# Every other pair of experts in blocks of 32 slots on four column groups, three pairs of expert weights held, the 32 pairs written out

## The diff under test

The pairs take turns: every even pair comes from the half of the experts with fewer tokens (pair 0, experts 0 and 1, is even too), every odd one from the other half. Even pairs are worked in blocks of 32 slots for each expert. Their gathered tokens are laid out twice in the 128 columns, and the products run on four column groups: of the gate and up products two groups take half of the contraction each and VectorE adds the halves; of the down products two groups take one half of the output columns each, and the scatter writes half rows. Weights of three pairs are held, and the room for the third comes from buffers that are no longer used by then (the tail's vectors are loaded later for it). The loops over pairs are written out. Outside of the experts, the small transfers of ScalarE are issued by GpSimd, two of the four copies of the first modulation rows go to VectorE, and the first piece of w_in is loaded in two halves.

```diff
 PAIRS = E // 2
+LCAP = 32
+MAXL = -(-N // LCAP)
+SETS = 3
...
+    posm = sb("posm", [P, 3, E + 2])
+    w_hl = sb("w_hl", [P, 3, 4, E + 2], F32R)
+    iota = sb("iota", [P, MAXB * CAP])
+    table = sb("table", [1, 2 * PAIRS + E + 2], I32)
     h2hl = sb("h2hl", [P, 5, KC, P], F32R)
     base_tok = sb_at("base_tok", [P, 3, D], F32, place["at"] - 4 * 5 * D)
-    gt2B = sb_at("gt2B", [P, 2, D], F32, RING + 8192 * NSLOT + 4 * KC * N)
...
+    xgL = sb("xgL", [P, KC // 2, 2, 2 * LCAP])
+    upper_k = sb("upper_k", [2 * LCAP, 2 * DE])
+    sums = sb("sums", [2 * LCAP, 2 * DE])
     silg = sb("silg", [P, DE])
...
+    TURNS, SPREAD = 5, 3
+    assert E - EARLY == 4 * TURNS * SPREAD
     FIRST_KEY = (N + 1) * E
 
...
     def pair_blocks(eng, b):
 
         b = num(eng, b)
...
-            sp.dma_start(dst, src).then_inc(ring_in[slots_of[n][0]], 16)
+            if n == FIRST_WIN:
+                for q in range(2):
+                    sp.dma_start(dst[:, :, 256 * q:256 * q + 256], src[:, :, 256 * q:256 * q + 256]).then_inc(ring_in[slots_of[n][q]], 16)
+            else:
+                sp.dma_start(dst, src).then_inc(ring_in[slots_of[n][0]], 16)
...
-                sp.dma_start(expert_w[u][:, q, :], src).then_inc(ring_in[3 * u + q], 16)
+                landed = ring_in[3 * u + q] if u < 4 else s["third_dn" if q == 2 else "third_gu"]
+                sp.dma_start(expert_w[u][:, q, :], src).then_inc(landed, 16)
...
+        sp.wait_ge(s["gt2_out"], 32)
+        sp.wait_ge(s["fin_ok"], KC)
         sp.wait_ge(s["table_ok"], 1)
-        with sp.Fori(1, PAIRS // 2) as it:
...
+        for x in range(2):
+            expert(4 + x, expert_at(sp, 4 + x, E - 1), GATE_UP + DOWN)
+
+        def next_pair(b, u):
+
+            further, first = pair_blocks(sp, b - SETS)
+            done = sp.snap(first + further + 1)
+            ab = [expert_at(sp, b * 2 + x, E - 1) for x in range(2)]
+            sp.wait_ge(s["pgu_ps"], done)
+            for x in range(2):
+                expert(2 * u + x, ab[x], GATE_UP)
+            sp.wait_ge(s["yd_ps"], done)
+            for x in range(2):
+                expert(2 * u + x, ab[x], DOWN)
+
+        with sp.Fori(1, PAIRS // SETS) as it:
+            for u in range(SETS):
+                next_pair(it * SETS + u, u)
+        for b in range(PAIRS // SETS * SETS, PAIRS):
+            next_pair(b, b % SETS)
+        further, first = pair_blocks(sp, PAIRS // SETS * SETS - 1)
+        sp.wait_ge(s["yd_ps"], sp.snap(first + further + 1))
+        for g in range(2):
+            sp.dma_start(gt2B[:, g, :], gt2_d[g].partition_broadcast(P)).then_inc(s["tail_in"], 16)
+        sp.dma_start(g_finB[:, :], g_final.partition_broadcast(P)).then_inc(s["tail_in"], 16)
 
         sp.wait_ge(s["y_rows"], 1)
         for q in range(TOPK):
...
-        with nc.allow_non_contiguous_dma(reason="vectors of a few hundred elements"):
-            for dst, src in small[3:]:
-                act.dma_start(dst, src).then_inc(s["small_in"], 16)
-        act.dma_start(pastf[:, :, :], cache_fox_logf[0, 0].rearrange("(j p) h -> p j h", p=P)).then_inc(s["cache_in"], 16)
-        for c in range(2):
...
-            for j in range(4):
+            for j in range(4 if r else 2):
                 act.copy(ada_row[32 * j:32 * j + 2, :], bank[b][32 * j:32 * j + 2, :]).then_inc(s["ada_row"], 1)
 
         ada_rows(0, 5)
 
         def split_hi(g):
 
-            piece_in(act, FIRST_WIN + g // 2)
+            if g == 1:
+                act.wait_ge(ring_in[slots_of[FIRST_WIN][1]], 16 * second_turn)
+            else:
+                piece_in(act, FIRST_WIN + g // 2)
             if g >= 2:
                 act.wait_ge(s["z_ps"], 2 * g - 2)
...
 
-        def slots_in(n):
+        def slots_in(n, few):
 
             for q in range(2):
                 act.wait_ge(s["xs_ps"], num(act, n * 2 + (q + 1)))
-                act.copy(xs[:, 4 * q:4 * q + 4, :], bank[q][:, :].rearrange("p (k n) -> p k n", k=4)).then_inc(s["xs_ok"], 1)
-
-        def gathered(n):
+                if few:
+                    half = slice(2 * LCAP * q, 2 * LCAP * q + 2 * LCAP)
+                    last = act.copy(xs[half, 0:4, :], bank[q][half, :].rearrange("p (k n) -> p k n", k=4))
+                else:
+                    last = act.copy(xs[:, 4 * q:4 * q + 4, :], bank[q][:, :].rearrange("p (k n) -> p k n", k=4))
+                last.then_inc(s["xs_ok"], 1)
+
+        def gathered(n, few):
 
             act.wait_ge(s["xg_ps"], num(act, n + 1))
-            for q in range(2):
-                last = act.copy(xg[:, 4 * q:4 * q + 4, :], bank[q][:, :].rearrange("p (k n) -> p k n", k=4))
+            if few:
+                last = act.copy(xgL[:, :, :, :], bank[1][:, :].rearrange("p (k q n) -> p k q n", k=4, q=2))
+            else:
+                for q in range(2):
+                    last = act.copy(xg[:, 4 * q:4 * q + 4, :], bank[q][:, :].rearrange("p (k n) -> p k n", k=4))
             last.then_inc(s["xg_ok"], 1)
 
-        def act_block(n):
+        def act_block(n, few, next_few):
             act.wait_ge(s["pgu_ps"], num(act, n + 1))
-            act.activation(silg[:, :], bank[3][:, 0:DE], ACT.Silu).then_inc(s["sl_ok"], 1)
-            slots_in(n + 1)
+            if few:
+                act.copy(upper_k[:, :], bank[3][2 * LCAP:P, :]).then_inc(s["sl_ok"], 1)
+                act.wait_ge(s["hid_ok"], num(act, n * 3 + 1))
+                act.activation(silg[0:2 * LCAP, :], sums[:, 0:DE], ACT.Silu).then_inc(s["sl_ok"], 1)
+            else:
+                act.activation(silg[:, :], bank[3][:, 0:DE], ACT.Silu).then_inc(s["sl_ok"], 2)
+            slots_in(n + 1, next_few)
             act.wait_ge(s["hidT_ps"], num(act, n + 1))
-            act.copy(hidT[:, :, :], bank[6][:, 0:2 * P].rearrange("p (j n) -> p j n", j=2)).then_inc(s["hidT_ok"], 1)
-            gathered(n + 1)
+            w = 2 * LCAP if few else P
+            act.copy(hidT[:, :, 0:w], bank[6][:, 0:2 * P].rearrange("p (j n) -> p j n", j=2)[:, :, 0:w]).then_inc(s["hidT_ok"], 1)
+            gathered(n + 1, next_few)
             act.wait_ge(s["yd_ps"], num(act, n + 1))
             act.wait_ge(s["y_gone"], num(act, n + 1))
-            act.copy(y_slot[:, 512:D], bank[5][:, :]).then_inc(s["y_act"], 1)
-
-        slots_in(0)
-        gathered(0)
-        with act.Fori(0, PAIRS // 2) as it:
-            for u in range(2):
...
+        gathered(0, light(0))
+        for b in range(PAIRS):
+            each_block(act, b, lambda n, j, last: act_block(n, light(b), light(b + 1) if last else light(b)))
         for i in range(3):
...
+        with nc.allow_non_contiguous_dma(reason="vectors of a few hundred elements"):
+            for dst, src in small[3:]:
+                pool.dma_start(dst, src).then_inc(s["small_in"], 16)
+            pool.dma_start(pastf[:, :, :], cache_fox_logf[0, 0].rearrange("(j p) h -> p j h", p=P)).then_inc(s["state_in"], 16)
+        for c in range(2):
+            pool.dma_start(states[:, 4, c, :], state_gla[0, 0, 2 * c:2 * c + 2].rearrange("h k v -> (h k) v")).then_inc(s["state_in"], 16)
         pool.memset(qA[FD:FD + 2, :, :], 1.0).then_inc(s["ones_ok"], 1)
         pool.wait_ge(s["ones_ok"], 1)
         pool.memset(kA[FD:FD + 2, :, :], 1.0).then_inc(s["ones_ok"], 1)
...
-        pool.iota(rank_i[:, EARLY:E].rearrange("p (i j x) -> p i j x", i=turns, j=SPREAD),
-                  pattern=[[2, turns], [2 * turns, SPREAD], [1, 2]], base=EARLY, channel_multiplier=0).then_inc(s["rt_zeros"], 1)
+        places = rank_i[:, EARLY:E].rearrange("p (i j t x) -> p i j t x", i=TURNS, j=SPREAD, t=2)
+        for t, first in ((0, (E + EARLY) // 2), (1, EARLY)):
+            last = pool.iota(places[:, :, :, t, :], pattern=[[2, TURNS], [2 * TURNS, SPREAD], [1, 2]], base=first, channel_multiplier=0)
+        last.then_inc(s["rt_zeros"], 1)
         pool.wait_ge(s["rt_zeros"], 8)
         pool.tensor_copy(rank_at[:, :], rank_i[:, :]).then_inc(s["rt_zeros"], 1)
         pool.wait_ge(s["rt_zeros"], 9)
...
             rows_at, halves_at, gone_at = num(pool, n + 2), num(pool, n + 1), num(pool, n * 16 + 16)
             pool.wait_ge(s["row_ok"], rows_at)
             pool.wait_ge(s["y_act"], halves_at)
             pool.wait_ge(s["y_dve"], halves_at)
             pool.tensor_tensor(seen[:, 0:1], zero[:, :], zero[:, :], ALU.add)
-            pool.indirect_dma_start(y_d[:, :], bass.IndirectOffsetOnAxis(ap=row[:, 0:1], axis=0), y_slot[:, :], None,
-                                    bounds_check=TOPK * N - 1, oob_is_err=False).then_inc(s["y_out"], 16)
+            if few:
+                pool.indirect_dma_start(y_halves, bass.IndirectOffsetOnAxis(ap=row[:, 0:1], axis=0), y_slot[:, 0:512], None,
+                                        bounds_check=2 * TOPK * N - 1, oob_is_err=False).then_inc(s["y_out"], 16)
+            else:
+                pool.indirect_dma_start(y_d[:, :], bass.IndirectOffsetOnAxis(ap=row[:, 0:1], axis=0), y_slot[:, :], None,
```

(227 more changed lines are left out.)

55 lines of the change are left out of this document (26 added, 29 removed).

## The computation

```python
def trunk_layer(x, c, ...):
    sh1, sc1, gt1, sh2, sc2, gt2 = ada_modulation(c, w_ada, b_ada)     # silu(c) @ w_ada + b_ada
    h = rms_norm(x, g_mix) * (1.0 + sc1) + sh1
    mix, ... = token_mixer(h, ...)                                     # starts with z = h @ w_in
    x = x + gt1 * mix
    h = rms_norm(x, g_ffn) * (1.0 + sc2) + sh2
    return x + gt2 * moe(h, ...)

# moe: 288 tokens, 64 experts, 8 experts for each token
scores = sigmoid(t @ w_router)
idx = top_k(where(emask, scores + b_router, -inf), 8)                  # emask: the best 4 of 8 groups
w = scores[idx] / sum(scores[idx]) * 2.5
for e in range(64):                                                    # tok = tokens that chose e
    yb = (silu(t[tok] @ w_gate[e]) * (t[tok] @ w_up[e])) @ w_down[e]   # 1024 -> 256 -> 1024
    acc[tok] += yb * w[tok, e]
# plus one shared expert of the same shape over all tokens
```

## Where the time went without the edit

| | before |
|---|---|
| time, median of 3 (lowest to highest) | 931.21 us (929.6 to 932.94) |
| profiled execution, its time and its span | 932.22 us, 930.4 us |
| busy: PE, DVE, ACT, POOL | 860.4, 268.6, 247.9, 88.4 us |
| gate and up products, L1174 | 1184 instructions (32 a block, 37 blocks), from 327.5 us, busy 263.9 us |
| down products, L1193 | 592 instructions (16 a block), to 881.9 us, busy 135.2 us |
| gather, L1150, and its transposes, L1157 | busy 97.8 us and 47.7 us |
| mean of silg (L634), hid (L1597), copy of a 128x512 tile (L623) | 384, 483, 586 ns |
| DMA | 273.84 MB, mean 294 GB/s; 427 GB/s in its fullest slices |
| mean granted clock of TensorE | 0.952 |

### Its profile

The page is one execution under the profiler, slowest core; times in us unless marked ns, Lnnn a source line. Parts: engine busy times, 40 slices in busy tenths (PEclk is TensorE's granted clock), DMA queues, the critical chain, the costliest instruction groups (busy, mean ns, idle before and its releaser), DMA issues.

```text
span 930.4 us, 13928 instructions
## 1 busy us (share of the span) xinstructions
PE 860.4 (92%) x4436; PEld 470.1 (51%) x4437; DVE 268.6 (29%) x797; ACT 247.9 (27%) x484; POOL 88.4 (10%) x189
## 2 busy tenths in 40 slices
PE   7699999797898999999999999999999999999962
PEld 3199983534686744444444444444444444444521
DVE  2354426435226611111211121121212112121118
ACT  2353424134113312131222212121222213121231
POOL 3000011200022000101101010101101010100000
PEclk9889989798798999999999999999999999999977
DMA  8934447452526369099995999699996999999183
GB/s 326 362 133 160 182 181 276 151 181 92 222 81 263 103 272 376 40 366 415 428 425 245 406 427 426 271 371 420 427 425 254 397 427 426 426 427 426 77 302 157
DMA packets 55370, 273.84 MB, mean 294 GB/s; under 512 B 12720, under 2 KB 13056, under 8 KB 27312
## 3 DMA queue, kind: packets, MB, share of 16 engines
q1 hardware_dynamic: 42064, 258.23, 68.3%
q0 software_dynamic: 6560, 12.55, 3.6%
q10 hardware_dynamic: 6720, 2.70, 1.1%
HBM read 261.34 MB, written 22.07 MB: 305 GB/s over the span
## 4 chain that ended last, share of the span: by engine, by line
PE 85%; DVE 5%; DMA 4%; ACTq 2%; issue 2%; ACT 1%; SPq 0%; POOL 0%; POOLq 0%; DVEq 0%
PE psum L1174 27%; PE psum L1193 13%; PE psum L1150 10%; PE psum L870 8%; PE psum L1157 4%; PE psum L1071 4%; DMA expert_w<-in_w_exp_down 3%; PE psum L840 3%; PE psum L1099 2%; PE psum L1166 2%; PE psum L1089 1%; ACTq L480 1%; PE psum L1183 1%; PE psum L1226 1%; PE psum L825 1%
## 5 line engine op out<-in xcount | busy, mean ns | idle before, releaser
L1174 PE MATMUL psum<-expert_w,xg 128*64 128x512 f32 x1184 | 263.9, 598 | 3.4 <-DMA expert_w<-in_w_exp_down 1.7
L1174 PEld LDWEIGHTS psum<-expert_w,xg 128*64 128x64 f32 x1184 | 85.8, 137 | 150.1 <-issue 149.4
L1193 PE MATMUL psum<-expert_w,hidT 128*64 128x512 f32 x592 | 135.2, 599 | 0.0
L1150 PE MATMUL psum<-h2hl,sel 128*128 128x512 f32 x380 | 97.8, 403 | 0.5 <-ACT acc L616 0.5
L1150 PEld LDWEIGHTS psum<-h2hl,sel 128*128 128x128 f32 x380 | 68.4, 188 | 43.7 <-issue 30.0
L634 ACT ACTIVATE silg<-psum 128x256 f32<-128x256 f32 x37 | 14.2, 384 | 260.9 <-PE psum L1174 260.9
L1193 PEld LDWEIGHTS psum<-expert_w,hidT 128*64 128x64 f32 x592 | 39.3, 137 | 69.6 <-issue 69.6
L1597 DVE SCALAR_TENSOR_TENSOR hid<-psum,ws,silg 128x256 f32<-128x256 f32 x37 | 17.9, 483 | 195.7 <-ACT silg L634 195.7
L623 ACT COPY xs<-psum 128x512 f32<-128x512 f32 x76 | 44.5, 586 | 58.1 <-PE psum L1150 58.1
L1607 DVE COPY y_slot<-psum 128x512 f32<-128x512 f32 x37 | 25.6, 691 | 117.7 <-PE psum L1193 117.7
L1157 PE MATMUL psum<-ident,xs 128*128 128x128 f32 x304 | 47.7, 280 | 0.5 <-ACT xs L623 0.2
(11 more groups left out here) (370 smaller groups left out, 846.5 us busy)
## 6 DMA issues: line engine op xcount, KB each, us to landing
expert_w<-in_w_exp_gate SPq DMA_DIRECT2D x64, 1024.0 KB, 9.9
expert_w<-in_w_exp_up SPq DMA_DIRECT2D x64, 1024.0 KB, 11.9
expert_w<-in_w_exp_down SPq DMA_DIRECT2D x64, 1024.0 KB, 12.7
ring<-in_w_ada SPq DMA_DIRECT2D x24, 1024.0 KB, 7.0
pair<-in_w_in SPq DMA_DIRECT2D x6, 2048.0 KB, 9.6
y_rank<-y_d SPq DMA_DIRECT2D x8, 1024.0 KB, 12.9
pair<-in_w_out SPq DMA_DIRECT2D x2, 2048.0 KB, 8.2
x_tok<-in_x_prompt SPq DMA_DIRECT2D x2, 512.0 KB, 4.1
```

The source lines that it names most:

```text
L1150: last = mm(bank[q][:, :], sel[:, t // 2, :, :], h2hl[:, t, 4 * q:4 * q + 4, :], start=t == 0, stop=t == 4)
L1174: last = mm(bank[3][CAP * x:CAP * x + CAP, :].rearrange("p (g n) -> p g n", g=2), xg[:, k, CAP * x:CAP * x + CAP], expert_w[2 * u + x][:, ...
L1193: last = mm(bank[4 + half][CAP * x:CAP * x + CAP, :], hidT[:, i, CAP * x:CAP * x + CAP], expert_w[2 * u + x][:, 2, o:o + 512], start=i == ...
```

## Measured

The kernel now needs 5.1% less time.

The changed kernel takes 883.72 us, median of four runs (882.8 to 884.52), against 931.84 us for the kernel before beside it: a ratio of 0.9486, 95% interval 0.9465 to 0.9507, faster by 48 us. The forecast was 937 us and slower.

The account below looks back on a forecast made before the run. The prediction took TensorE's instruction stream, not the transfers, to bound the expert stage. It summed 931 - 8 (start) - 4 (transposes) + 14.6 (extra block) + 5 (code fetches) - 2 (waits) = 937 us, slower, range 918 to 956 us.

Parts of the forecast that it names:

- four groups pass no more columns than two: Expert products: narrow blocks issue as many 512-column instructions as wide ones, saving only about 0.25 us each, 4 us for 17.
- the waits: Expert stage: TensorE's waits for weights, 1.7 us in all before, would go, minus 2 us.
- A third set of weights has little to remove: Expert stage: TensorE's instruction stream bounds it, not transfers; products wait for weights only twice, 1.7 us in all.
- The other side, priced at 850 us: Expert stage: four groups run side by side, narrow blocks about 9.5 us, 198 MB at 427 GB/s bound; faster given 0.27.
- The number of blocks: Expert stage: pair 0 needs a second narrow block, the lighter half fits; 38 blocks instead of 37, plus 14.6 us.
- The start: Kernel start: without ScalarE's small transfers on the chain until 38.5 us, the projection begins about 8 us earlier, minus 8 us.
- Written-out pairs: Loops over pairs: new code is fetched at each jump, mostly hidden behind running products; estimated plus 5 us.

## Review

### Why the prediction was wrong

**The main cause.** The change is 48 us faster because products on four column groups run at twice the rate of products on two. The 32 gate and up instructions of a 32-slot block take 3.57 us against 7.02 us for a 64-slot block, the 16 down ones 1.85 against 3.58. With the gate and up products of those blocks forced onto two column groups, they took 7.0 us and the kernel 926.75 us instead of 883.7. Of these 43 us about 25 are the products' own (17 x 3.4 = 58 us more work, less the 33 us of waits and slow products that it hides); the others are stalls, and slow products behind them, that this run shows in addition and that are treated below. With no narrow blocks at all the kernel took 928.3 us. To collect the whole gain, the third set of weights is needed as well: without it the kernel took 909.7 us.

**The step that failed: "four groups pass no more columns than two".** The prediction let a narrow block cost as much as a wide one, 14.6 us, where 9.7 us were measured: 38 blocks at that price are 83 us more than the 477 us that the trace shows, which is more than the whole miss of 53 us. I took the price of a product on four groups from the only such products in the kernel before, those of the modulation vectors: 8 instructions in 2.01 us, 0.25 us each, near the 0.22 us of the expert products on two groups. I compared the number of groups, the columns and the type, and not how the moving operand is read. The modulation weights are read at a step of eight float32 values, 32 bytes; the expert weights in runs of 256 values. With the expert weights read at that same step, four groups took 7.46 us for 32 instructions (0.23 us each, the very price of the modulation products) and two groups 14.84 us. So my row held two effects that cancel: twice the rate from the groups, half the rate from the stride. The trace before also bore a mark of it: one of the modulation instructions lasts 1,097 ns, and one of the contiguous expert products 592 ns. With the step put on the expert products one of them lasts 1,097 ns too, on two groups as on four. What the sum missed the other way is the waits: they were to go (minus 2 us), and with the slow products behind them they grew by 29 us.

The Trainium skill bears on both. "TensorE: Matmul & The Clock Gate", in the section Measured speedup vs the span model, lists three column tiles of 32 columns at 2.38 times one; the runs here agree in kind, with 2.0 times from two groups to four. "SBUF — State Buffer", under Door 1: The DMA port swizzle, says that reads which go to a new 16-byte line each time pay a penalty and puts the free stride at four fp32 values; the step of eight here costs a factor of 2.1, which agrees in kind.

**"A third set of weights has little to remove": right for the kernel before, wrong for the changed one.** With three sets but no narrow blocks the kernel took 928.3 us, hardly less than before. With narrow blocks and two sets it took 909.7 us, with both 883.7 us: the set is worth 26 us once TensorE is fast enough to wait. Each part alone gives 4 and 21 us, the start's 5 us in both, and together they give 48. I had priced the third set in the kernel before, whose products waited 1.7 us for weights.

**The other side, priced at 850 us.** The prediction named it as its strongest rival: four groups do run side by side, narrow blocks fall to about 9.5 us, and 198 MB at 427 GB/s bound the stage. That mechanism is what happened (9.7 us), and I gave it too little chance. Its time was 34 us too low. From 322 to 830 us the transfers moved 201.84 MB, which is 476 us at 424 GB/s and not 464, and from 375 to 425 us they stood idle for another 15 us or so (shares 0.59 and 0.83) while a pair of three wide blocks was worked. So TensorE waits 22.9 us for weights in five places, and the products behind a wait run at a lower granted clock. With each gate and up matrix loaded by half, a third fewer weight bytes for the same products, the kernel took 851.7 us: there the blocks set the end (322.5 + 477 + 48 = 848 us).

**The number of blocks was right.** The scattered bytes had told that pair 0 needs a second narrow block and that the middle of the ranking fits into 32 slots: 38 blocks, 21 wide and 17 narrow. At 9.7 us the extra block costs 9.7 us, not 14.6.

**The start gave 5.0 us in this pair of traces, not 8.** The first expert product begins at 322.5 us instead of 327.5. In the six variants, which share this start, it begins at 319.4 to 321.3 us, 6 to 8 us before 327.5, so single traces differ by up to 3 us here, and the 8 us are not refuted; at the projection, where the start ends, the gain is 4.0 us in the changed kernel (44.58 us instead of 48.54). Without the transfers that ScalarE issued, the chain passes through the 64 modulation products, 14.84 us, which end at 35.97 us; I had not asked what stood next behind the wait that the change removes. They are the strided ones.

**Written-out pairs cost next to nothing in the changed kernel, and I had put 5 us.** Its trace shows 0.2 us of stall without a releaser inside the stage. The code is not free for sure. With no narrow blocks there are four such stalls, 4.8 us, and with the narrow products on two groups five, 12.6 us. The instruction queues moved 0.90 MB in the changed kernel's stage against 0.05 MB before, and each of these nine stalls ends 2.2 to 2.6 us after a 16 KB packet starts on one of those queues (at 461.76 us, for one, with the stall's end at 463.94). That points at TensorE waiting for its code. But the strided kernel and the one with fewer bytes, whose stages TensorE bounds as well, show none and 1.2 us with the same written-out pairs. What makes a fetch late is therefore open, and no run took the writing-out away.

### What to carry to other kernels

Before a row is used as the price of another operation, compare all that the instruction reads (stride, type, operand sizes) and look at its mean duration as well as at the distance between two; a row that differs in two ways may show two effects that cancel. Here products with 32 output rows were worth putting on four column groups, with the contraction or the output columns split to fill them, and their moving operand is to be read in runs. A deeper buffer is priced in the kernel with the faster engine and not in the one before: ask what bounds the stage after the first part of the change, and test the parts together.

### What the runs showed of the hardware that was not expected

Each column group takes a 512-column float32 instruction every 0.43 us, whether two or four groups are at work: in the changed kernel four start together at that distance, with two groups only two do. The groups are not held to the order of issue either. With all products of groups 0 and 1 issued before those of groups 2 and 3, the second two started 1.75 us in, while the first still had starts to come until 3.0 us, and the 32 instructions took 5.31 us, between the 3.57 us of alternating groups and the 6.99 us of two groups only. For the 8 instructions of each half of the down products the order made no difference (1.87 against 1.85 us). And a float32 product of 512 columns reads its moving operand at half the rate with a step of 32 bytes, on two groups as on four.
